# Dense attention: turns of the weights alternate one by one with the products of values, in 18 of 64 banks of turns

### What is the reference?

```python
def attend(qblk):
    s = jnp.einsum('bqhd,bkhd->bhqk', qblk, k).astype(jnp.float32)
    p = jax.nn.softmax(s, axis=-1)
    return jnp.einsum('bhqk,bkhd->bqhd', p.astype(v.dtype), v)

o = lax.map(attend, qb)
o = o.transpose(1, 0, 2, 3, 4).reshape(B, S, B_HEADS * V_DIM)
return o @ w_o
```

### Which lines change?

A new function emits, for two blocks of keys, a turn of one query block followed at once by one matmul of values, four times over: one full bank of turns and two blocks of values. It replaces separate calls in nine places: the first head of groups 1 to 3, and the second and third head of groups 0 to 2, two banks in each, 18 in all. The work of ScalarE, VectorE and GpSimd and its order stay as they are, and so do the number and shapes of TensorE's instructions.

```diff
+            def values_among_transposes(done, c0, hd, i):
+
+                n, u = done % HG, T_B + B_T[hd][i]
+                pe.wait_ge(pt_free, u - 1)
+                for c in (c0, c0 + 1):
+                    pe.wait_ge(pt_free, T_B + B_T[done][c] + 1)
+                    if c == 0:
+                        if n == 0:
+                            pe.wait_ge(proj_free, U_B + B_FREED[B_PROJ_V[done // HG][1]][1])
+                        if done:
+                            pe.wait_ge(o_read, done)
+                        else:
+                            pe.wait_ge(o_free, O_B)
+                    for part, weights in enumerate((bpt_lo, bpt_hi)):
+                        qb = 2 * (c - c0) + part
+                        if i == 0:
+                            pe.wait_ge(p_ready, 16 * GROUPS + HG * hd + qb + 1)
+                        turned = pe.transpose(banks[3 + u % 2][:, qb * P:(qb + 1) * P],
+                                              s_b[:, hd % 2, qb, i * P:(i + 1) * P], ident[:])
+                        if qb == NT - 1:
+                            turned.then_inc(pt_done, 1)
+                        last = pe.matmul(banks[5][:], bv[:, c, n, :], weights[:, n % 2, c, :],
+                                         start=c == 0 and part == 0, stop=c == NT - 1 and part == 1)
+                if c0 == 2:
+                    last.then_inc(o_done, 1)
+
@@ first head of groups 1 and 2 @@
                     scores(hd + 1, 0)
                     b_q(g + 1, 0)
-                    values(hd - 1, 0)
-                    values(hd - 1, 1)
-                    transposes(hd, 0)
-                    transposes(hd, 1)
-                    values(hd - 1, 2)
+                    values_among_transposes(hd - 1, 0, hd, 0)
+                    values_among_transposes(hd - 1, 2, hd, 1)
                     b_v(g, 0)
-                    values(hd - 1, 3)
                     scores(hd + 1, 1)
@@ second head of groups 0 to 2 @@
                     scores(hd + 1, 3, mark=True)
-                    values(hd - 1, 0)
-                    transposes(hd, 2)
-                    transposes(hd, 3)
-                    values(hd - 1, 1)
-                    values(hd - 1, 2)
-                    values(hd - 1, 3)
+                    values_among_transposes(hd - 1, 0, hd, 2)
+                    values_among_transposes(hd - 1, 2, hd, 3)
@@ third head of groups 0 to 2 @@
                     scores(hd + 1, 0)
                     scores(hd + 1, 1)
                     b_turn_q(g + 1, 0)
                     transposes(hd, 0)
                     scores(hd + 1, 2)
-                    values(hd - 1, 0)
-                    values(hd - 1, 1)
-                    values(hd - 1, 2)
-                    transposes(hd, 1)
-                    transposes(hd, 2)
-                    values(hd - 1, 3)
+                    values_among_transposes(hd - 1, 0, hd, 1)
+                    values_among_transposes(hd - 1, 2, hd, 2)
                     b_k(g + 1, 0)
```

### What does the profiler show before the change?

How to read it: one execution, slowest core, us unless ns; L and a number is a source line. 1 busy time by engine, 2 the same in 40 slices (tenths; PEclk the granted TensorE clock), 3 DMA queues, 4 the chain that set the end, 5 groups by cost and what they waited for, 6 DMA issues and landing times.

```text
span 1133.9 us, 18573 instructions
## 1 busy us (share of the span) xinstructions
PE 1115.0 (98%) x7114; PEld 1002.5 (88%) x7114; DVE 885.0 (78%) x1309; ACT 538.9 (48%) x1053; POOL 592.6 (52%) x523
## 2 busy tenths in 40 slices
PE   8999999999999999999999999999899999999997
PEld 8877778899988999988998888888899889999886
DVE  6688868999757899767389888769999646999654
ACT  6387824565401556411287777635555203556202
POOL 6467756567225666333156445654765217775241
PEclk9999999999999999999999999999999999999999
DMA  7411125133234334233211001134333334333321
GB/s 196 113 38 38 38 75 149 47 106 109 81 102 132 94 96 112 77 102 99 85 40 41 20 20 38 38 111 112 100 90 98 102 109 118 93 95 100 104 77 75
DMA packets 175399, 98.34 MB, mean 87 GB/s; under 512 B 7880, under 2 KB 171216, under 8 KB 175312
## 3 DMA queue, kind: packets, MB, share of 16 engines
q1 hardware_dynamic: 175296, 97.16, 30.0%
q10 hardware_dynamic: 16, 0.00, 0.0%
HBM read 94.01 MB, written 2.10 MB: 85 GB/s over the span
## 4 chain that ended last, share of the span: by engine, by line
PE 90%; DVE 5%; ACT 2%; issue 2%; POOL 1%; ACTq 0%; DVEq 0%; POOLq 0%
PE bank L1656 21%; PE bank L1660 21%; PE bank L1659 21%; PE bank L2096 15%; PE bank L2368 2%; PE bank L2387 1%; PE bank L2390 1%; PE bank L1886 1%; PE bank L1870 1%; DVE x_lo L2983 1%; PE bank L1901 1%; PE bank L2299 1%; DVE w_lo L2983 1%; PE bank L1902 1%; ACT s_a L1162 0%
## 5 line engine op out<-in xcount | busy, mean ns | idle before, releaser
L1656 PE MATMUL bank<-f_hi,w_lo 128*128 128x512 f32 (+1 forms) x363 | 139.7, 385 | 0.0
L1660 PE MATMUL bank<-f_hi,w_hi 128*128 128x512 f32 (+1 forms) x363 | 139.0, 383 | 0.0
L1659 PE MATMUL bank<-f_lo,w_hi 128*128 128x512 f32 (+1 forms) x363 | 138.9, 383 | 0.0
L834 POOL TENSOR_SCALAR w_hi<-raw 128x1408 fp32r<-128x1408 f32 x32 | 44.6, 1395 | 179.6 <-PE bank L1660 152.2
L1656 PE MATMUL bank<-x_hi,w_lo 128*128 128x256 f32 (+1 forms) x392 | 119.7, 305 | 0.0
L1660 PE MATMUL bank<-x_hi,w_hi 128*128 128x256 f32 (+1 forms) x392 | 118.7, 303 | 0.0
L1659 PE MATMUL bank<-x_lo,w_hi 128*128 128x256 f32 (+1 forms) x392 | 118.7, 303 | 0.0
L848 POOL TENSOR_TENSOR s<-raw 128x512 f32<-128x512 f32 x40 | 67.3, 1682 | 97.0 <-DMA raw<-in_ffn_w_gu 87.1
L1314 ACT ACTIVATE m_u<-bank 128x256 f32<-128x256 f32 x80 | 30.7, 383 | 143.3 <-PE bank L2096 98.2
L2096 PE MATMUL bank<-t_hi,x_lo 128*128 128x256 f32 x320 | 91.5, 286 | 4.7 <-DVE x_lo L2983 4.7
L1656 PE MATMUL bank<-t_hi,g_lo 128*128 128x256 f32 x320 | 90.8, 284 | 0.1
(11 more groups left out here) (386 smaller groups left out, 3667.4 us busy)
## 6 DMA issues: line engine op xcount, KB each, us to landing
raw<-in_ffn_w_gu SPq DMA_DIRECT2D x80, 512.0 KB, 5.2
raw<-in_ffn_w_down SPq DMA_DIRECT2D x32, 704.0 KB, 4.6
w_raw<-in_a_w_qkv SPq DMA_DIRECT2D x10, 512.0 KB, 4.9
w_raw<-in_a_w_o SPq DMA_DIRECT2D x8, 512.0 KB, 4.0
w_raw<-in_ffn_w_gu SPq DMA_DIRECT2D x8, 512.0 KB, 3.9
w_raw<-in_b_w_o SPq DMA_DIRECT2D x8, 512.0 KB, 3.8
w_raw<-in_b_w_in SPq DMA_DIRECT2D x4, 672.0 KB, 4.0
w_raw<-in_b_w_uq SPq DMA_DIRECT2D x4, 576.0 KB, 3.9
```

The source lines that it names most:

```text
L834: pool.tensor_scalar(w_hi[m % 2][:, 0:cols], raw_slot[r % 2][:, 0:cols], 1.0, 1.0, ALU.mult, ALU.mult) \
L1656: first = pe.matmul(o, ll, rh, start=start, stop=False)
L1659: pe.matmul(o, lh, rl, start=False, stop=False)
L1660: return pe.matmul(o, lh, rh, start=False, stop=stop)
```

### What were the times without the change?

| what | before |
| --- | --- |
| median of 3 runs | 1135.97 us (1135.6 to 1136.67) |
| profiled execution | 1135.66 us, span 1133.9 us, granted clock 0.996 |
| TensorE matmuls, whole span | 1115.0 us busy (98%) |
| TensorE, 600 to 720 us from the start | 120 of 120 us busy, granted clock 1.00 |
| VectorE, 600 to 620 and 640 to 660 us | 17.96 and 18.03 of 20 us busy |
| turns of weights (L2368), 256 of them | 272 ns median duration, 589 to 731 us |
| products of values, low part (L2387), 64 | 395 ns median duration |
| products of values, high part (L2390), 64 | 393 ns mean duration |

### What was expected?

The prediction took TensorE, busy in all of the 120 us from 600 to 720, to set the time. With alternation saving 0, 1135.97 + 2.4 + 0.3 gave about 1138.6 us, range 1133.0 to 1141.0.

### Faster or slower?

Run time went up by 0.61%.

| what | before | after |
| --- | --- | --- |
| median of 6 runs | 1135.41 us (1134.17 to 1136.67) | 1142.55 us (1141.05 to 1143.19) |
| ratio to before, 95% interval | | 1.0061 (1.0051 to 1.0071) |
| profiled execution, its span | 1135.66 us, 1133.9 us | 1143.19 us, 1141.4 us |
| from the first whole product of scores to the last | 139.87 us (583.08 to 722.95) | 145.99 us (583.95 to 729.94) |
| TensorE busy from 600 to 720 us | 120 us | 116.44 us |

The account below looks back on a forecast made before the run.

Parts of the forecast that it names:

- alternation saves nothing: In the alternated pairs on TensorE: a pair of turn and product stays at 0.11 + 0.23 us, saving put at 0.
- the second heads wait: Second heads of a group: turn 3 full later, so the turn of queries waits; 3 x 0.8 = 2.4 us.
- the other six places cost 0.3 us in all: Other six places: second bank late by 0.5 to 0.9 us but with work ahead of its next use; 0.3 us.
- the strongest case on the other side: All 72 turns: product hides the load completely, 3.7 us saved, 1132.3 us or about 1135 with waits; chance of faster 0.25.

### Why was the prediction wrong?

The prediction was 1138.6 us, with 1133.0 to 1141.0 as its range; the kernel took 1142.55 us, against 1135.41 before. The direction held, the size did not: 2.7 us were forecast and 7.1 measured, of which the trace finds 6.12 in the attention.

In what follows a turn is one 128 x 128 transpose of weights, and four of them fill a bank; a place is one of the nine stretches in which two banks of turns were mixed with the products of values.

The main cause of the slowdown is that TensorE, busy without a gap here before (120 of 120 us from 600 to 720), now waits for VectorE to empty a bank, seven times by name and three times by a smaller delay of 0.17 to 0.18 us, because the change moved when banks of turns are begun and when they are full, while ScalarE's and VectorE's lists kept their order. With one exponential moved ahead in ScalarE's list and the third heads and the first head of group 3 in their old order, 10 of the 18 banks were still alternated, TensorE waited nowhere in the attention, and the kernel took 1.0003 times the time of before (0.9994 to 1.0012), where the change had 1.0061.

- **That alternation saves nothing: right.** A turn and a product in alternation cost 0.345 us, against 0.11 for a turn among turns and 0.23 for a product among products. That a product hides the load of a turn but a turn not that of a product is a reading of the rows (the product's load starts with the turn ahead of it, 644.35 against 644.34, and is 0.19 long) that no run tests by itself. The kernel just named, with its 40 pairs, would have been 2.1 us below before if the load of a turn had been hidden completely, at 0.05 saved a pair; its interval, 0.7 below to 1.4 above, excludes that.
- **That the second heads wait: right in mechanism, and nearly in size.** The step was that turn 3 is full about 1.1 us later, that ScalarE does the exponential only behind it and VectorE the low parts only behind that exponential, so that the turn of queries waits; it was put at 0.8 us in each of three places (0.6 and 0.2 for the bank behind it), 2.4 in all. The trace has 0.88 to 0.89 (0.75 and 0.13), 2.66 in all. The high part of turn 3, the exponential and the low parts started within 0.05 us of the forecast, once the 2.64 us are added by which everything was late there already. With only that exponential moved ahead of turn 3's high part in ScalarE's list, and all 18 banks alternated, the three places added 0.01 to 0.02 us each and the kernel's ratio to before fell from 1.0061 to 1.0029.
- **That the other six places cost 0.3 us in all: the step that failed.** They cost 3.3 us: 2.54 in the three third heads and 0.77 in the first head of group 3; only the first heads of groups 1 and 2 cost nearly nothing. The prediction asked when the second bank of each place would be full, and found work ahead of its next use. It did not ask when the first bank is begun. In a third head the first turn used to come behind three blocks of values, 1.38 us of products (645.31 to 646.69 us). VectorE began the low part of the turned queries, which frees the bank, at 645.00 and took 0.69, so there was 1.0 us to spare. With the turn moved ahead of all three blocks 0.4 us were missing, and VectorE was 0.16 later still by the wait in the second head ahead; the trace after has waits of 0.42 to 0.43 there and 0.50 in group 3. The lateness of the second bank, which was held to be covered, cost 0.17 to 0.18 in each third head too: ScalarE's high part of that bank delays its next exponential, this VectorE's sum, and this the first product of the next head. That chain is read from the rows and agrees with the order in which the four products came ahead of the four turns: there the bank was full about 0.2 us later still, and the third heads kept 0.37 to 0.43 although the wait ahead of the first turn was gone. With these four places put back and the others left alternated, the ratio was 1.0027 (1.0017 to 1.0036) and the changed part 3.24 us shorter than with the whole change.
- **That the strongest case on the other side was a hidden load:** it did not occur. What was missing was a case on the same side: a second kind of wait, the one ahead of the first turn.

The two groups of places account for the loss nearly by simple addition: moving the exponential took 3.07 us off the changed part, putting back the third heads and the first head of group 3 took 3.24, both together 5.95 of 6.12. The single effects add up to 0.36 more than both together, mainly since the first also shortened the waits of the third heads, from 0.42 or 0.43 to 0.27 or 0.28. The last 1.0 us between the medians' 7.1 and the trace's 6.12 is not explained by any instruction that changed; single traces differ by as much before the attention begins, and the kernel before itself had a median of 1135.41 us in the six runs beside the change and of 1136.98 in 25 others.

The share of busy time over the whole span shows none of this: TensorE's matmuls are 98% busy in both profiles. Only in the stretch of the change, 600 to 720 us, does it fall, from 120 to 116.44 us. The Trainium skill states, in "Perfetto Trace Analysis", section "Identifying the Most-Contended Engine", that matmul busy time is no good measure of how near TensorE is to its limit. The trace agrees, since over the whole span the busy time even rose, from 1115.0 to 1118.9 us, for the same matmuls in a slower kernel.

### What carries over to other kernels?

When instructions are mixed on one engine, draw up for each buffer both when it is begun and when it is full, and follow each to the fixed lists of the other engines: here a first use that moved ahead of work which covered a release cost as much as a last use that came late. Mixing short with long matmuls is no gain by itself: here a pair cost 0.345 us, the sum of its parts. Where a late producer can't be avoided, moving one unrelated instruction ahead of it in the consumer's list may be a large part of the repair: here one exponential was worth 3 us of the changed part's 6.12.

### What did the runs show that was not expected?

A wait costs more than the trace names. Behind the second head the wait is given as 0.60 us, but from the scores' last matmul to the turn of queries it is 0.98 us and not 0.23, so 0.75 more; in the third head 0.43 is named, and the distance grew from 0.24 to 0.82, so by 0.58. In both it is 0.15 us above the named wait. And a delay can have no name at all: in each third head 0.17 to 0.18 us went at a product that had to wait until VectorE had added up the head before it out of the same bank, without a line in the view of waits. And the place of the last turn within its block matters by itself: with the four turns in a row at the block's end and not spread among the products, the bank was full about 0.23 us later, and the second heads cost 1.12 us each where alternation had 0.89.
